# Placing the loads for the dense stage, and 11 V rows, in the last group of a two-layer diffusion trunk

## The edit

The four turned tiles, all requested at the fifth query of the last group, are requested one a query from the fifth to the eighth. The first two U chunks move from the fifth query to the tenth and eleventh, the first block of `g` from the ninth to the thirteenth, and the `h2` rows of the second gather tile from unit 124 to unit 131. In the last output units (120 to 127) VectorE adds 25 V rows instead of 36; the 11 others fall to the rows of the dense stage.

```diff
-               **{s: 5 for s in range(120, 124)}, **{s: 4 for s in range(124, 128)}, 128: 2, 129: 6, 130: 2,
+               **{s: 4 for s in range(120, 124)}, **{s: 3 for s in range(124, 127)}, 128: 2, 129: 6, 130: 2,
                **{s: 4 + s % 2 for s in range(131, 144)}}
...
-                if d == 124:
+                if d == 131:
                     sp.wait_ge(dots_done, 1)
                     sp.wait_ge(st_h2[GATHER[1] % 2], 16 * (GATHER[1] // 2 + 1))
                     sp.dma_start(h2g[:], T["h2"][GATHER[1]]).then_inc(h2g_in, 16)
-                if kind == "query" and g == NG - 1 and j == 4:
+                if kind == "query" and g == NG - 1 and 4 <= j < 4 + ND:
+                    i = j - 4
                     sp.wait_ge(st_h2t, 16 * ND)
-                    for i, t in enumerate(DENSE):
-                        sp.dma_start(h2t[:, :, i * P:(i + 1) * P], T["h2t"][t].rearrange("p (k n) -> p k n", k=DC)).then_inc(h2t_in, 16)
-                    for s in range(2):
-                        sp.dma_start(ut_in[:, s, :], T["peer_u"][0, s * P:(s + 1) * P, :]).then_inc(u_in[s], 16)
-                if kind == "query" and g == NG - 1 and j == 8:
+                    sp.dma_start(h2t[:, :, i * P:(i + 1) * P], T["h2t"][DENSE[i]].rearrange("p (k n) -> p k n", k=DC)).then_inc(h2t_in, 16)
+                if kind == "query" and g == NG - 1 and j in (9, 10):
+                    s = j - 9
+                    sp.dma_start(ut_in[:, s, :], T["peer_u"][0, s * P:(s + 1) * P, :]).then_inc(u_in[s], 16)
+                if kind == "query" and g == NG - 1 and j == 12:
                     sp.wait_ge(h_out, 2 * TILES)
...
                     load_g(0, 0)
```

## What the kernel has to compute

```python
def peer(x, w_q, keys, u_tab, v_tab):
    ...
    q = (xt @ w_q).reshape(T, PEER_HEADS, 2, PEER_DK // 2)
    s = jnp.einsum('thpd,hpkd->thpk', q, keys, preferred_element_type=jnp.float32)
    ...   # the 16 best (e1, e2) of each head; ids = e1 * N_KEYS + e2; gw = softmax of their scores
    def blk(args):
        xi, ii, gi = args
        act = jax.nn.gelu(jnp.einsum('tkd,td->tk', u_tab[ii], xi, preferred_element_type=jnp.float32))
        return jnp.einsum('tk,tkd->td', (gi * act).astype(x.dtype), v_tab[ii])
```

## The kernel as it stood

| | |
|---|---|
| median of 3 runs | 4370.15 us (4369.12 to 4376.98) |
| the profiled execution | 4376.66 us, its span 4375.0 us |
| TensorE busy | 3967.7 us (91%) |
| VectorE busy | 2953.4 us (68%) |
| GpSimd busy | 1541.9 us (35%) |
| ScalarE busy | 1040.8 us (24%) |
| moved by DMA | 1134.97 MB, mean 259 GB/s |

### Profiler output for the unedited kernel

How to read it: one execution, slowest core, us unless ns; L and a number is a source line. 1 busy time by engine, 2 the same in 40 slices (tenths; PEclk the granted TensorE clock), 3 DMA queues, 4 the chain that set the end, 5 groups by cost and what they waited for, 6 DMA issues and landing times.

```text
span 4375.0 us, 41693 instructions
## 1 busy us (share of the span) xinstructions
PE 3967.7 (91%) x12950; PEld 2141.3 (49%) x12950; DVE 2953.4 (68%) x6616; ACT 1040.8 (24%) x2316; POOL 1541.9 (35%) x1524
## 2 busy tenths in 40 slices
PE   6999998899999988689776799999999999999993
PEld 1444446666655555456454344444444444444441
DVE  0111116743325897799886888988998989886778
ACT  0111112334411155567552111111111111111110
POOL 0000000100000015422455565665655655665553
PEclk8999998769999999899988899999999999999997
DMA  8111125622247349876799999999999999999995
GB/s 298 76 49 54 54 80 152 192 59 76 64 125 222 107 152 370 307 245 216 264 338 327 392 377 346 375 366 375 372 380 371 378 370 376 375 378 376 367 354 220
DMA packets 558252, 1134.97 MB, mean 259 GB/s; under 512 B 44364, under 2 KB 305996, under 8 KB 552928
## 3 DMA queue, kind: packets, MB, share of 16 engines
q0 software_dynamic: 187312, 680.61, 41.0%
q1 hardware_dynamic: 355768, 408.99, 28.0%
q10 hardware_dynamic: 14976, 43.00, 2.5%
HBM read 1048.12 MB, written 84.33 MB: 259 GB/s over the span
## 4 chain that ended last, share of the span: by engine, by line
PE 55%; DVE 13%; DMA 4%; issue 3%; SPq 1%; POOL 1%; ACT 0%; DVEq 0%; POOLq 0%; ACTq 0%
PE tl_ps L2069 19%; PE tl_ps L2085 19%; PE tl_ps L1911 4%; PE tl_ps L1981 4%; PE tl_ps L2061 2%; PE tl_ps L1929 2%; DVE late L2363 2%; DVE tl_ps L2371 1%; PE tl_ps L1954 1%; DVE tl_hot_or_fin L2447 1%; POOL late L1812 1%; DMA big<-in_peer_u 1%; PE tl_ps L1885 1%; SPq L1720 1%; DMA late<-in_peer_u,ids 1%
## 5 line engine op out<-in xcount | busy, mean ns | idle before, releaser
L2085 PE MATMUL tl_ps<-big 128*128 128x512 f32 x2048 | 906.2, 596 | 20.2 <-POOL big L1824 16.6
L2069 PE MATMUL tl_ps<-big 128*128 128x512 f32 x2048 | 903.8, 594 | 0.0
L1812 POOL DMA_INDIRECT late<-in_peer_u,ids x536 | 556.5, 1038 | 832.7 <-DVE late L2363 652.0
L1812 POOL DMA_INDIRECT late<-in_peer_v,ids x536 | 541.6, 1010 | 507.7 <-DVE tl_ps L2371 275.6
L2085 PEld LDWEIGHTS tl_ps<-big 128*128 128x128 f32 x2048 | 381.7, 191 | 456.0 <-issue 438.4
L2069 PEld LDWEIGHTS tl_ps<-big 128*128 128x128 f32 x2048 | 380.9, 191 | 431.3 <-issue 431.3
L2371 DVE SCALAR_TENSOR_TENSOR tl_ps<-late,big,tl_ps 128x1024 f32<-128x1024 f32 x410 | 527.8, 1287 | 35.7 <-DVE tl_ps L2371 0.9
L2363 DVE SCALAR_TENSOR_TENSOR late<-late,tl_ps 128x1024 f32<-128x1024 f32 x408 | 475.1, 1216 | 1.5 <-DMA late<-in_peer_u,ids 0.7
L1911 PE MATMUL tl_ps<-big 128*128 128x384 f32 x1152 | 399.0, 497 | 2.9 <-DVE tl_route_or_g L2329 2.3
L387 PE MATMUL pj_ps_z<-big,late 128*128 128x512 f32 (+1 forms) x864 | 352.2, 567 | 8.5 <-DMA big<-in_w_in 7.8
L2270 ACT COPY big<-tl_ps 128x512 f32<-128x512 f32 x256 | 149.4, 584 | 868.8 <-PE tl_ps L2061 868.4
(11 more groups left out here) (341 smaller groups left out, 4711.9 us busy)
## 6 DMA issues: line engine op xcount, KB each, us to landing
big<-in_peer_u SPq DMA_DIRECT2D x128, 512.0 KB, 7.2
big<-in_peer_v SPq DMA_DIRECT2D x128, 512.0 KB, 9.2
big<-in_w_merge SPq DMA_DIRECT2D x72, 512.0 KB, 4.0
s_g<-late ACTq DMA_DIRECT2D x32, 1024.0 KB, 6.4
tl_route_or_g<-s_g SPq DMA_DIRECT2D x32, 1024.0 KB, 21.0
big<-in_w_peer_q SPq DMA_DIRECT2D x48, 512.0 KB, 7.3
big<-in_w_branch SPq DMA_DIRECT2D x72, 256.0 KB, 4.4
late<-in_w_ada SPq DMA_DIRECT2D x8, 2048.0 KB, 8.0
```

The source lines that it names most:

```text
L1812: nc.gpsimd.indirect_dma_start(ring[slot_of[n]], None, table[0], bass.IndirectOffsetOnAxis(ap=keep.ids[:, at:at + 1], axis=0)).then_inc(ro ...
L2069: mm = nc.tensor.matmul(ps_a, utt[:, s % 2, k, :], h2t[:, k, :], start=(k == 0), stop=(k == DC - 1))
L2085: mm = nc.tensor.matmul(ps_o[v % 2][:, b, :], w[:, slot, i * P:(i + 1) * P], vch[:, slot, b * 512:(b + 1) * 512], start=(c == 0), stop=(c ...
```

## Timing with the edit

The kernel now needs 0.57% less time.

The changed kernel takes 4348.04 us, median of 5 runs (4340.93 to 4353.8), against 4370.15 us (4364.1 to 4382.17, 5 runs) before: a ratio of 0.9943, 95% interval 0.9922 to 0.9965. That is faster by 22.1 us of the medians. The profiled execution's span is 4352.1 us, against 4375.0 us. In the changed file a line of the tail block has a number higher by one.

What follows compares the result with a forecast made beforehand. The prediction took TensorE to set the pace in the dense stage and to wait in the last output units and queries ahead of it. Its terms, 19 + 9 - 4 = 24 us, gave 4346 us, range 4328 to 4363 us.

Steps and rivals of the forecast that it cites:

- The query weights: Last queries: the starved query's weights asked for some 35 us sooner, later ones perhaps late by about 7 us; 19 us of 26.
- The output units: Last output units: 11 V rows fewer free 14 us of VectorE, of which TensorE gains 9 us.
- the wait for the tile: End of the output units: TensorE's 19.97 us wait for the first normalised tile gives 6 us.
- the units themselves: Output units no longer wait for VectorE's one-hot rows: about 3 us gained.
- The dense stage: The 11 rows fit in VectorE's wait there; nearly full DMA engines and the stage's start give back 4 us.
- The rival way out: Dense stage bound by DMA: 11 rows cost 15 us, TensorE waits longer for gated weights, no gain, near 4380 us.

## Looking back

### Why the prediction was right, and where its terms were off

The forecast was 4346 us (4328 to 4363 us) and the time is 4348.04 us. The total is right because errors of its terms cancel, and that is luck: the query weights gave 10 us less than forecast, and the dense steps, from which nothing was forecast, gave 11 us. With the first add of the dense stage put back to its old row, which takes most of that unforecast gain away, the kernel took 4361.71 us, at the edge of the range.

**The main cause.** The larger part is the 11 V rows taken out of the last output units: with that alone the kernel took 4356.75 us against 4374.74 us before (ratio 0.9960), the unforecast gain in the dense steps included, which the rows bring. With the moved loads alone it took 4362.97 us (0.9975). In the traces the whole change saves 26.4 us between the first of the output matmuls and the last tile's finish: 13.7 us in the output units, 9.0 us in the queries and 11.1 us in the dense steps, less 7.4 us lost where the dense stage starts.

**The query weights: 19 us forecast, 9.0 us measured.** The forecast held that SP, asking for one turned tile a query, would ask for the starved query's weights some 35 us sooner, and that the queries behind would wait about 7 us. The weights of the eleventh query, the starved one, did come in time. But the wait moved one query on and is 18.30 us, not 7 us: the twelfth query's weights took 14.00 us to issue and landed 43 us after the issue began. The step that failed is the price of a weight load beside the gathers: it was taken as small, and the turned tiles as what held the queue. But the DMA engines moved no more with the requests spread: 404 GB/s before and 405 GB/s after, from 2250 to 2290 us, at a busy share of 1.04 both times. Most of it is row gathers: of 33.85 MB moved from 2230 to 2320 us in the changed kernel, 21.86 MB are GpSimd's. With 12 V rows fewer in the queries, and the same order of requests, the wait was 2.43 us and the queries 17.9 us shorter. With the turned tiles put behind all weights instead, two waits of 13.8 us together were left. So spreading the requests gained something, and most of what was left was bytes. The Trainium skill, "DMA: Bandwidth & Descriptors", section "Issuing engines are not separate DMA queues", says that transfers started by SyncE, ScalarE or GpSimd run on the same 16 engines and interleave; the trace agrees, with a weight load on SyncE's queue issued in 20.40 us, and in 5.06 us where GpSimd had 12 rows fewer to fetch.

**The output units: 9 us forecast, 13.7 us measured.** The mechanism was right: VectorE's rows ended later than TensorE's last output matmul, and the chain to the normalised tile starts with the later of the two. Two terms were small: the wait for the tile fell by 7.2 us (19.97 to 12.74 us) where 6 us were forecast, and the units themselves by 6.4 us where 3 us were. A unit took up to 7.35 us with 5 rows and takes 6.04 us with 3 or 4: TensorE no longer waits about 1 us a unit for the one-hot rows (masks of ones and zeros) from which it builds `g`, and which VectorE makes between its V rows.

**The dense stage: a loss of 4 us forecast, a gain of 3.7 us measured.** This step missed a mechanism. The start of the stage does lose 7.4 us: VectorE, with 11 rows more ahead of the tile's end, no longer stands 12.83 us waiting for the tile's residual rows. DVE timeline there, before and changed:

```profile
2420.42 1.23 DVE L2385 TENSOR_TENSOR big<-big 128x1024 f32<-128x1024 f32 x1 [12.83 <-DMA tl_acc<-s_x]
```

```profile
2414.68 1.23 DVE L2386 TENSOR_TENSOR big<-big 128x1024 f32<-128x1024 f32 x1
```

The gathers go on through that pause, and TensorE waits 16.81 us for the sixth U chunk, where before it waited 12.99 us for the first gated weights. The kernel with the rows alone shows the same loss and the one with the loads alone doesn't; that the gathers delay the chunk is argued and was not tried by itself.

The steps behind gain 11.1 us. Of these, 3.0 us are the first value product, which no longer stands behind the 12.99 us wait and takes 7.03 us, not 10.05 us. The rest comes from a shift: the change moved the row at which the steps begin, and with it the steps at which a tile of rows ends; before, one of VectorE's adds of a step's value product fell on the very row behind which the gelu is counted. VectorE waits 4.24 us for the gelu there, not 10.83 us. GpSimd, which gates the weights in between its gathers and waits for VectorE to be done with rows, then has the gated weights 0.47 us late and not 3.64 us, and a U chunk that came 2.37 us late is in time. With only the first add put back to the row of before, these waits came back and the kernel took 4361.71 us, 13.7 us more than the changed one: the dense steps were 10.2 us longer, and the stage's start 5.4 us.

**The rival way out** was a dense stage bound by DMA, in which the 11 rows would cost 15 us and the time be near 4380 us. It was wrong. Busy time by engine (PE, PEld, DVE, ACT, POOL), then granted clock, DMA share and GB/s, in 400 us of the stage, first before, then changed:

```profile
3000.00:3400.00 400.00, 400.00 (x1095) 187.71 (x1094) 352.01 (x608) 48.88 (x87) 235.75 (x243) 1.00 0.99 370
```

```profile
3000.00:3400.00 400.00, 400.00 (x1097) 187.90 (x1096) 355.96 (x635) 48.32 (x86) 240.58 (x249) 1.00 1.00 377
```

TensorE is busy throughout in both, while the DMA engines move 2% more. At a DMA share of 0.99 they could still carry more.

### What to carry to other kernels

Beside gathers that held the DMA engines at 405 GB/s, moving requests took the wait for weights only from 25.96 to 18.30 us, and taking 12 rows out of the stretch took it to 2.43 us: look for a later stage in which another engine sets the pace and let it carry the bytes. When work is counted off against steps of another engine, a shift of the count shifts every meeting point between the two; check the waits at those points in the new trace, since 10 of the 26 us here hung on such a shift, and one number put them back. Judge terms by stretches between fixed events, not by the total, which hid errors of 10 us here.

### What the runs showed of the hardware that was not expected

- A wait can cost more than its length. The value product behind the 3.64 us wait took 8.83 us at a granted clock of 0.81 (the share of full speed that TensorE was given, a mean of its two levels, 1.2 and 2.4 GHz), where others take 7.03 us at 1.00; the first, behind 12.99 us, took 10.05 us at 0.71. The length of the wait doesn't fix the price: behind another wait of 3.64 us, with the first add put back, the product took 10.18 us at 0.70.
- SyncE's issue of one 512 KB load of query weights took from 0.37 us to 20.40 us within 45 us in the changed kernel, with the DMA share at 1.04 in each 20 us from 2230 to 2290 us; the busy share does not show it.
- Executions come to the last output units at different times, from 2112.45 to 2120.61 us over the seven traces, though the work ahead of them is the same in all; the output units themselves repeat to a hundredth (61.25 or 61.26 us in the five with 25 rows there).
